# Reordering issues and banks in a hybrid encoder step: row loads at the start, halves of the output projection, one score tile's banks, one pair sum at the end

### What is the reference?

```python
h = x @ w_in                                          # keys fk, queries fq, values fv, and the HGRN2 columns
mix = concat([hgrn2_readout(o, zg, gain), fox_attention(q, k, v)], axis=-1) @ w_out
x = layer_norm(ALPHA * x + mix, ln1_g, ln1_b)         # x1
q = x @ xa_wq                                         # 4 heads of 256
s = einsum('blhd,bmhd->bhlm', q, mem_k) * 256 ** -0.5 # 256 memory rows
x = layer_norm(ALPHA * x + (softmax(s) @ mem_v) @ xa_wo, ln2_g, ln2_b)
# top-1 of 4 groups, then top-2 of its 8 experts; 32 experts with D_EXPERT = 512
y[token] = sum over its 2 experts of gate * ((silu(x @ w_gate[e]) * (x @ w_up[e])) @ w_down[e])
x = layer_norm(ALPHA * x + y, ln3_g, ln3_b)
```

### What was edited?

Four edits. (1) At the start SyncE issues two quarters of tile 0's rows ahead of the first weights, ScalarE the other two, and ScalarE loads its table before it issues tile 1's rows. (2) In the output projection tile t's PSUM banks come from three pairs instead of two (tile 8 uses bank 0), and the attention half of tile t + 2 follows the recurrence half of tile t; tile 8's attention half comes after tile 7's, both ahead of tile 6's recurrence half. The ring of banks of the query products starts at bank 1. (3) The scores of tile 1 in the cross attention go to banks 6 and 7. (4) VectorE makes the pair sum of tile 1 in the last stage.

```diff
--- before.py
+++ after.py
@@ -269,7 +269,7 @@
         order_i = at(R + 25472, 1).bitcast(I32)
         g1 = view(0, "t n", t=NT, n=D)
         g2 = view(9216, "t n", t=NT, n=D)
-        PE_SUMS = (1, 3, 5, 7)
+        PE_SUMS = (3, 5, 7)
         scrap = at(R + 9216, D)
 
         psum = ctx.enter_context(nc.psum_tensor("psum", [P, 8 * BANK], F32))
@@ -812,7 +812,7 @@
 
             def out_half(t, fox):
 
-                key, banks, n = ("YO", t), [[4, 5], [6, 7]][t % 2], rows_of(t)
+                key, banks, n = ("YO", t), [[4, 5], [6, 7], [2, 3]][t % 3] if t < NT - 1 else [0], rows_of(t)
                 if fox:
                     free_banks(pe, key, banks, None)
                 for k in range(4, 8) if fox else range(4):
@@ -837,13 +837,13 @@
             weights(pe, "wo0")
             pe.wait_ge(hg_ready, HH)
             for t in range(NT):
-                if 2 <= t < NT - 1:
-                    out_half(t, True)
-                if t == NT - 2:
+                out_half(t, False)
+                if t < NT - 3:
+                    last = out_half(t + 2, True)
+                if t == NT - 4:
                     out_half(NT - 1, True).then_inc(wo1_free, 1)
-                out_half(t, False)
-
-            products = [0]
+
+            products = [1]
 
             def query_product(n, i):
 
@@ -898,7 +898,7 @@
             for s in range(NT + 4):
                 if s < NT:
                     n, g = rows_of(s), int(s == NT - 1)
-                    ps = free_banks(pe, ("XS", s), [0, 1], "act")
+                    ps = free_banks(pe, ("XS", s), [6, 7] if s == 1 else [0, 1], "act")
                     for h in range(XH):
                         for k in range(2):
                             last = mm(ps[0:n, h * MEM:(h + 1) * MEM], qT[:, 2 * h + k, cols_of(s)], mkT[:, g, 2 * h + k, :],
@@ -1093,8 +1093,8 @@
         @block.sync
         def _(sp):
             with nc.allow_non_contiguous_dma(reason="small parameters by column"):
+                quarter_rows(sp, 0, (2, 3))
                 sp.dma_start(wslot[0][:, 0:4], w_p[:, 0:4, off["fk"]:off["fk"] + 512]).then_inc(fk_half, 16)
-                quarter_rows(sp, 0, (3,))
                 sp.dma_start(wslot[0][:, 4:8], w_p[:, 4:8, off["fk"]:off["fk"] + 512]).then_inc(w_loaded[0], 16)
                 for t in range(2, NT):
                     quarter_rows(sp, t, range(4))
@@ -1375,9 +1375,9 @@
                 take(last, key)
 
 
-            quarter_rows(act, 0, range(3))
+            quarter_rows(act, 0, range(2))
+            act.preload_act_table_set("natural_log_exp_and_others")
             quarter_rows(act, 1, range(4))
-            act.preload_act_table_set("natural_log_exp_and_others")
             act.wait_ge(consts_ready, 1)
             for t in range(NT):
                 if t >= 1:
```

### What does the profiler show before the change?

How to read it: one execution, slowest core, us unless ns; L and a number is a source line. 1 busy time by engine, 2 the same in 40 slices (tenths; PEclk the granted TensorE clock), 3 DMA queues, 4 the chain that set the end, 5 groups by cost and what they waited for, 6 DMA issues and landing times. The chain is left out here.

```text
span 1748.4 us, 30708 instructions
## 1 busy us (share of the span) xinstructions
PE 1606.2 (92%) x13367; PEld 991.9 (57%) x13367; DVE 785.7 (45%) x1297; ACT 283.6 (16%) x669; POOL 204.2 (12%) x246
## 2 busy tenths in 40 slices
PE   7999999999999998998998999988989888888973
PEld 3564556656664555444886666565656555555541
DVE  3303567428462454356222444574544434434336
ACT  1332346311010343000101101000000000000005
POOL 0000000000100331004411000003111111111103
PEclk9999999999999999999999999978999999999997
DMA  8271021011110232535013112287999999999967
GB/s 224 98 218 49 1 87 62 1 49 48 60 41 9 91 108 101 212 108 207 0 49 133 48 36 85 97 351 276 420 422 420 423 420 420 423 421 423 421 241 297
DMA packets 84189, 332.29 MB, mean 190 GB/s; under 512 B 14696, under 2 KB 38376, under 8 KB 71504
## 3 DMA queue, kind: packets, MB, share of 16 engines
q1 hardware_dynamic: 61392, 288.39, 42.3%
q10 hardware_dynamic: 15936, 21.11, 3.7%
q0 software_dynamic: 6720, 20.72, 3.2%
HBM read 290.41 MB, written 39.78 MB: 189 GB/s over the span
## 5 line engine op out<-in xcount | busy, mean ns | idle before, releaser
L1013 PE MATMUL psum<-arena 128*32 128x256 f32 x5376 | 314.8, 395 | 57.7 <-DMA arena<-in_moe_w_up 52.0
L1013 PEld LDWEIGHTS psum<-arena 128*32 128x32 f32 x5376 | 196.8, 114 | 172.8 <-issue 78.3
L540 PE MATMUL psum<-arena 128*128 128x512 f32 x528 | 232.2, 598 | 11.7 <-DVE arena L1676 11.0
L525 PE MATMUL psum<-arena 128*128 128x352 f32 x624 | 185.3, 459 | 0.0
L540 PEld LDWEIGHTS psum<-arena 128*128 128x128 f32 x528 | 100.1, 192 | 132.0 <-issue 130.8
L1662 DVE COPY arena<-psum 128x512 f32<-128x512 f32 (+8 forms) x115 | 67.7, 589 | 215.8 <-PE psum L540 128.0
L525 PEld LDWEIGHTS psum<-arena 128*128 128x128 f32 x624 | 118.3, 190 | 65.2
L1027 PE MATMUL psum<-arena 128*32 128x256 f32 x2688 | 151.8, 379 | 3.6 <-issue 2.9
L2391 POOL DMA_INDIRECT arena<-x_rows,consts x84 | 79.8, 950 | 637.3 <-DVE arena L2148 376.6
L2121 DVE TENSOR_SCALAR arena<-arena 128x256 f32<-128x256 f32 (+1 forms) x34 | 11.1, 326 | 261.6 <-ACT arena L1604 261.6
L1027 PEld LDWEIGHTS psum<-arena 128*32 128x32 f32 x2688 | 96.8, 110 | 52.2 <-issue 3.3
(11 more groups left out here) (304 smaller groups left out, 1753.0 us busy)
## 6 DMA issues: line engine op xcount, KB each, us to landing
arena<-in_moe_w_gate SPq DMA_DIRECT2D x32, 2048.0 KB, 31.5
arena<-in_moe_w_down SPq DMA_DIRECT2D x32, 2048.0 KB, 38.5
arena<-in_moe_w_up SPq DMA_DIRECT2D x32, 2048.0 KB, 36.2
arena<-in_w_in SPq DMA_DIRECT2D x6, 2048.0 KB, 9.3
y_blocks<-arena ACTq DMA_DIRECT2D x1, 9216.0 KB, 51.8
x_rows<-arena SPq DMA_DIRECT2D x15, 512.0 KB, 2.6
arena<-x_rows SPq DMA_DIRECT2D x56, 128.0 KB, 2.9
y_blocks<-arena ACTq DMA_DIRECT2D x64, 96.0 KB, 23.2
```

The lines of the kernel that those rows point to most:

```text
L525: last = mm(ps[:, c * BANK:c * BANK + THIRD], lhs(k), rhs[:, k, c * THIRD:(c + 1) * THIRD], start=(k == 0), stop=(k == KD - 1))
L540: last = mm(ps[0:n, c * 512:(c + 1) * 512], lhs(k), rhs(k)[:, c * 512:(c + 1) * 512], start=(k == 0), stop=(k == KD - 1))
L1013: last = mm(out, xeT[:, b, a, k, :], w[:, :, k, j * P:(j + 1) * P], start=(k == 0), stop=(k == KD - 1))
```

### How long did it take before?

| | us |
|---|---|
| time, median of 3 runs (lowest to highest) | 1749.68 (1748.94 to 1750.76) |
| the profiled execution's own time | 1750.21 |
| its span in the profile | 1748.4 |
| TensorE busy | 1606.2 (92% of the span) |
| VectorE busy | 785.7 (45%) |
| ScalarE busy | 283.6 (16%) |
| TensorE waiting for gate and up weights of the experts | 52.0, in 17 waits |
| TensorE waiting for the gathered rows at the end | 20.3, in 3 waits |
| TensorE waiting for the first transposed rows | 11.0, once |
| TensorE waiting for the query weights | 4.6, once |
| mean transfer rate from 0 to 12 us | 253 GB/s |

### What happened to the run time?

The edit hardly moved the run time (+0.23%).

| | before | after |
|---|---|---|
| time, median of 13 runs each (lowest to highest), us | 1750.76 (1747.73 to 1753.11) | 1754.81 (1752.77 to 1757.73) |
| ratio to before, 95% interval | | 1.0023 (1.0016 to 1.0031) |
| profiled execution, span in us | 1748.4 | 1751.3 |

A forecast was written before the change was run, and what follows sets the result against it. TensorE was taken as nearly always busy before the expert stage, so its idle time at four places counts: 8.8 − 2.6 − 4.0 − 0.8 = +1.4 us on 1749.7, predicted 1751.0 us, range 1747.0 to 1754.5.

The forecast's parts named there:

- The output projection costs 8.8 us: Output projection: tile 6 complete 8.8 us later, so the query weights' load and TensorE's query products start later: +8.8 us.
- The doubt that the load might go out early: Query weights: if their load went out early, the 4.6 us pause would vanish and the kernel take 1737.7 us; chance 5%.
- The strongest way to slower, 1755.6 us: Query weights land 2 us later, TensorE at lower clock 1 us more, start gains only 1 us; slower overall 0.22.
- The rows first gain 2.6 us at the start: Opening: rows land near 4.5, first weight half gates at 8 to 8.5 us instead of 10.9: −2.6 us.
- The second score tile's banks gain 4.0 us: Cross attention: second tile's maximum follows first tile's scaling at 937.8 instead of 941.82, first output product with it: −4.0 us.
- VectorE's extra sum gains 0.8 us at the end: Last stage: tile 1 summed early, tile 3's centring begins at about 1727.3 instead of 1728.12: −0.8 us.

### Why was the prediction wrong?

The main cause of the 4 us loss: in the new order tile 6's recurrence half runs behind tile 7's and tile 8's attention halves, so tile 6 was complete 8.3 us later (807.37 instead of 799.05), and SyncE issues the load of the query weights behind tile 6's write-back. TensorE waited 12.6 us for these weights instead of 4.6. With the output projection put back and the other edits kept, the kernel took 1746.01 us (ratio to before 0.9972); with the new order alone 1759.40 us (1.0056); and with the new order kept and the load issued ahead of SyncE's last pass 1741.88 us (0.9960), with no wait for the load at all.

The prediction had this loss nearly right. The step that failed is the size of the gains set against it: 7.4 us were forecast for the other three edits together, and with the output projection put back they gained 3.9 us (2.8 to 7.0 by the interval). Most of what is missing belongs to two terms, the opening and the cross attention.

Point by point:

- **The output projection costs 8.8 us.** The forecast was that two attention halves ahead of tile 6's recurrence half delay tile 6, and with it the load and the query products. Right in mechanism and nearly in size: the wait grew by 8.0 us in the changed kernel and by 8.3 with the new order alone. A half took about 7.0 us (14.00 for two), not 6.9, and TensorE stood 0.6 us ahead by then (814.06 against 814.66), so tile 6 was 8.3 us late and not 8.8. Its way from its first VectorE step to the load took 10.35 us instead of 10.95, and the load 10.85 instead of 11.2. The doubt that the load might go out early because its old weights are released early did not come true: it went out at 817.72, 17 us after the release.
- **The strongest way to slower, 1755.6 us.** It comes near the measured 1754.81, but only one of its three parts came true, so the nearness is luck. The weights did not land 2 us later (10.85 us after their issue, 11.2 before), and the longer pause did not cost TensorE another 1 us of its clock: the first 56 query matmuls took 14.42 us behind the pause of 12.6 us and 14.41 us behind that of 4.6. Only the small gain of the start came as this case had it.
- **The rows first gain 2.6 us at the start.** This step failed, by 1.6 us in the mean. The rows landed at 4.97, near the 4.5 forecast, but the estimate that the first weight half lands at 8 to 8.5 us (2 MB at 253 GB/s) was too early. TensorE waited for it until 9.95 in the changed kernel, until 11.07 with the output projection put back, and until 10.31 with the load moved. The mean start is 10.44, against 11.08 in four profiles with the old opening (11.01, 11.23, 11.03, 11.03), a gain of 0.6 us. The first tile's copy out of PSUM (20.73, 21.22, 20.01, 20.40 before; 18.51, 21.13, 19.20 with the new opening) came 1.0 us sooner in the mean. Both factors of the estimate were off. The rate from 0 to 10 us was 228 GB/s, by which 2 MB take 8.8 us. And by then 2.28 MB had been moved: 1.57 MB were tile 0's rows and the first half, and the other 0.71 MB were tile 1's rows from ScalarE and the second weight half and later rows from SyncE, which were under way too. That these took the share of the first half is argued from the rates and not isolated by a run. The Trainium skill, in DMA: Bandwidth & Descriptors, section Issuing engines are not separate DMA queues, says that transfers issued by different engines run on the same 16 DMA engines and interleave. This trace agrees: from 0 to 12 us SyncE's queue took 61.1% and ScalarE's 22.9% of the 16 engines' time, together their whole share of 0.84, and from 8 to 10 us, with the half not yet landed, the share was 1.07.
- **The second score tile's banks gain 4.0 us.** The earlier start was right to 0.1 us (4.1). The step that failed is the silent assumption that the product behind the pause runs as fast as before. It took 6.44 us instead of 3.84, at a granted clock of 0.50, and the stretch from the first score product to the first product with `xa_wo` fell from 25.11 to 23.63, only 1.5 us. With the output projection put back it was 22.48, with the load issued early 22.87 and with the new banks alone 22.42; with the old banks and the new order of halves, 26.79. So the gain is 3.1 us between the means (25.95 and 22.85), with about 1 us of scatter either way. With the new banks alone and the pauses filled by matmuls that nothing reads, the product took 3.84 us and the stretch 20.99. The Trainium skill, in TensorE: Matmul & The Clock Gate, section What's actually happening, has the array at 1.2 GHz after idle time and at 2.4 GHz after sustained work; these rows agree, with 0.50 behind the pause and 1.00 where the pause was filled.
- **VectorE's extra sum gains 0.8 us at the end.** From the first gather to the issue of the last store the changed kernel needed 42.17 us, the kernel before 43.36. Over all profiles it is 42.4 in the mean of three with the new sum (42.17, 42.10, 42.99) and 42.9 of four with the old (43.36, 42.94, 42.61, 42.73): about 0.5 us, no more than the scatter. Tile 3's centring, from which the forecast took its 0.8 us, came 22.9 us after the first gather instead of 25.4, so 2.5 us sooner, but the end did not follow it by as much. Small as forecast, by a path that the prediction did not have.

With the measured terms the sum is +8.0 − 1.0 − 3.1 − 0.5 = +3.4 us; the time moved by 4.05 (ratio 1.0023, interval 1.0016 to 1.0031, which is 2.8 to 5.4 us). The forecast of +1.4 us, no change, missed because the gains were taken too large: the start by 1.6 us and the cross attention by 0.9 in the means (2.5 in the profiled execution), with the loss itself well placed. Its range ended at 1754.5, 0.3 us below the result; that the result fell just outside owes something to chance, as the kernel before itself stood at 1749.68 in the 3 runs that the prediction went by and at 1750.76 in 13.

What stays open: single profiles differ by a few us in places that the change doesn't touch. From the first product with `xa_wo` to the first expert product, the kernel before needed 230.65 us and the changed kernel 228.73, with 227.6 to 229.2 in the five others. And the gain of the opening is not to be told from scatter at the end of the output projection: the last product there began at 814.06, 814.45 and 817.43 in the three kernels with the new opening and between 814.66 and 818.01 in the four with the old one. What makes these differ wasn't tried, so a single pair of profiles (1748.4 and 1751.3) doesn't give the loss to better than about 2 us.

### What carries over to other kernels?

Before you release a buffer earlier so that a load can start sooner, look at what stands ahead of that load in the list of the engine that issues it, and what the new order of work does to those entries. Here SyncE issued the load behind the store of a tile that had become 8.3 us later, so the release came 17 us ahead of the issue and was worth nothing, while moving the issue by itself turned a loss of 0.23% into a gain of 0.40%. And where one of two inputs of the first product is brought forward, the other one becomes the gate, so the gain is the distance to that one's landing, which has to be read for the new order with all transfers under way counted.

### What was not expected of the hardware?

- With less idle time the loss at the lower clock moved, and did not go. The kernel before had two pauses of 3.5 and 3.6 us, and the score product between them took 5.41 us, at 0.66 in its stretch, where the next tile's took 3.62. The changed kernel had 1.6 and 3.2 us with only a transposition of 1.1 us between, both score products ran at 1.00, and the output product behind the pauses took 6.44 us, at 0.50 for most of it, instead of 3.84. In the three other kernels with the same pauses it took 5.26 to 5.66 us, so the loss was 1.4 to 2.6 us, against 1.8 us before. Eleven matmuls that nothing reads kept the clock at 1.00 there.
- The same opening, executed three times in three kernels, let the first product start at 9.95, 10.31 and 11.07 us, a scatter wider than the 0.6 us that the reordering gained.
